# GpSimd for the low parts and VectorE for two shift columns in the first norm of a diffusion trunk

**Trace summary.** The page is one execution under the profiler, slowest core; times in us unless marked ns, Lnnn a source line. Parts: engine busy times, 40 slices in busy tenths (PEclk is TensorE's granted clock), DMA queues, the critical chain, the costliest instruction groups (busy, mean ns, idle before and its releaser), DMA issues.

```text
span 1906.4 us, 27997 instructions
## 1 busy us (share of the span) xinstructions
PE 1864.8 (98%) x10208; PEld 1607.7 (84%) x10208; DVE 1156.6 (61%) x1854; ACT 680.1 (36%) x1144; POOL 149.7 (8%) x228
## 2 busy tenths in 40 slices
PE   8999999999989999999999999999999999989997
PEld 6888888898966888888889888888898999978886
DVE  7877772355477487777325887742263435666764
ACT  4332222233368333232223323222243322545552
POOL 0010000100301210000000010000000000010000
PEclk9999999999999999999999999999999999989999
DMA  8466643334510255665333565633353220545554
GB/s 319 153 202 196 197 149 100 92 115 151 150 46 1 67 167 192 195 196 184 92 91 119 174 213 187 193 97 104 91 171 106 89 88 23 177 155 176 189 169 127
DMA packets 81884, 271.82 MB, mean 143 GB/s; under 512 B 9489, under 2 KB 14865, under 8 KB 81809
## 3 DMA queue, kind: packets, MB, share of 16 engines
q1 hardware_dynamic: 62354, 201.58, 32.4%
q0 software_dynamic: 19456, 69.22, 12.0%
HBM read 267.62 MB, written 1.05 MB: 141 GB/s over the span
## 4 chain that ended last, share of the span: by engine, by line
PE 91%; DVE 5%; issue 2%; ACT 1%; DMA 0%; POOL 0%; POOLq 0%; SPq 0%; DVEq 0%; ACTq 0%
PE pt L1366 20%; PE pt L1369 19%; PE pt L1367 19%; PE pt L1341 7%; PE pt L1340 3%; PE pt L1613 2%; PE pt L1615 2%; PE pt L1614 2%; PE pt L1510 2%; PE pt L1743 2%; PE pt L1745 2%; PE pt L1744 2%; PE pt L1681 1%; PE pt L1514 1%; PE pt L1439 1%
## 5 line engine op out<-in xcount | busy, mean ns | idle before, releaser
L828 DVE TENSOR_TENSOR wl<-raw,wh 128x1024 fp32r<-128x1024 f32 (+2 forms) x394 | 432.2, 1136 | 477.0 <-ACT wh L558 473.0
L1366 PE MATMUL pt<-xh,wh 128*128 128x512 f32 (+1 forms) x1312 | 494.3, 377 | 0.1
L1367 PE MATMUL pt<-xh,wl 128*128 128x512 f32 (+1 forms) x1312 | 493.7, 376 | 0.0
L1369 PE MATMUL pt<-xl,wh 128*128 128x512 f32 (+1 forms) x1312 | 492.3, 376 | 0.0
L558 ACT CAST wh<-raw 128x1024 fp32r<-128x1024 f32 (+2 forms) x394 | 364.3, 970 | 237.6 <-PE pt L1369 148.7
L840 DVE CUSTOM_DVE_ANT_0 pt<-modw,raw 128x1024 f32<-128x1024 f32 x256 | 305.6, 1253 | 13.9 <-DMA modw<-in_mod_rows 13.9
L1369 PEld LDWEIGHTS pt<-xl,wh 128*128 128x128 f32 x1312 | 247.0, 188 | 45.0
L1366 PEld LDWEIGHTS pt<-xh,wh 128*128 128x128 f32 x1312 | 247.0, 188 | 44.8 <-issue 0.3
L1367 PEld LDWEIGHTS pt<-xh,wl 128*128 128x128 f32 x1312 | 247.0, 188 | 44.6
L1366 PE MATMUL pt<-uh,wh 128*128 128x512 f32 x396 | 154.1, 389 | 0.0
L1367 PE MATMUL pt<-uh,wl 128*128 128x512 f32 x396 | 154.1, 389 | 0.0
(11 more groups left out here) (202 smaller groups left out, 2693.9 us busy)
## 6 DMA issues: line engine op xcount, KB each, us to landing
raw<-in_ffn_w SPq DMA_DIRECT2D x238, 512.0 KB, 3.9
modw<-in_mod_rows POOLq DMA_DIRECT2D x128, 512.0 KB, 4.5
raw<-in_ret_w_in SPq DMA_DIRECT2D x48, 512.0 KB, 4.3
raw<-in_diff_w_in SPq DMA_DIRECT2D x24, 512.0 KB, 4.4
raw<-in_ffn_w SPq DMA_DIRECT2D x32, 256.0 KB, 3.8
raw<-in_ret_w_out SPq DMA_DIRECT2D x16, 512.0 KB, 4.1
region<-in_mod_rows SPq DMA_DIRECT2D x8, 512.0 KB, 14.3
region<-in_mod_start SPq DMA_DIRECT2D x8, 512.0 KB, 15.2
```

The lines of the kernel that those rows point to most:

```text
L828: nc.vector.tensor_tensor(flat(wl[:, s, cut]), raw[:, raw_slot(late, s, p), 0:part_rows * CW], flat(wh[:, s, cut].bitcast(F32)), ALU.subtr ...
L1366: nc.tensor.matmul(bank, w_hi[:, k, cut], hi(k), start=a, stop=False)
L1367: nc.tensor.matmul(bank, w_lo[:, k, cut], hi(k), start=False, stop=False)
L1369: return nc.tensor.matmul(bank, w_hi[:, k, cut], lo(k), start=False, stop=b)
```

**Timings so far.**

| what | value |
|---|---|
| median time | 1907.8 us |
| span of the profiled execution | 1906.4 us |
| TensorE busy, share of the span | 98% |
| VectorE, ScalarE, GpSimd busy | 61%, 36%, 8% |
| TensorE's share of the chain that ended last | 91% |
| granted TensorE clock over the span | 0.995 |
| granted clock from 40 to 50 us, and in each other slice of 10 us from 0 to 110 us | 0.83, and 1.00 |
| the first norm's products on TensorE | 24.46 us to 61.85 us |
| first row sum of `late_unit` | 61.43 us |
| first product of gate and up (L1109), which waits for that unit in VectorE's order | 66.12 us |
| first fetches' rows on their way, issue to landing (up to 70 us) | 3.9 us |

**Task.**

```python
def _rms(x, eps=NORM_EPS):
    xf = x.astype(jnp.float32)
    return (xf * lax.rsqrt(jnp.mean(xf * xf, axis=-1, keepdims=True) + eps)).astype(x.dtype)

def _modulate(h, shift, scale):
    return _rms(h) * (1.0 + scale) + shift

def _swiglu(h, w13, w2):
    a, b = jnp.split(h @ w13, 2, axis=-1)
    return (jax.nn.silu(a) * b) @ w2

# in reference(), for each layer i
ml = _split_mod(silu(c) @ mod_w[i] + mod_b[i])          # nine vectors of 1024
h = h + 0.5 * ml[2] * _swiglu(_modulate(h, ml[0], ml[1]), ffn1_w13[i], ffn1_w2[i])
...
```

**Change tried.** GpSimd does the eight subtractions that VectorE did, in the same order and into the same tiles. The shift columns of tiles 3 and 6 are made by VectorE as row sums, two each, in `start_products`, and no longer by TensorE; their matrix comes in the layout of the scale rows.

```diff
-START_ROW_SHIFTS = ()
+START_ROW_SHIFTS = (3, 6)
 START_ROWS = [(part, d) for d in range(DT) for part in ("scale", "shift") if part == "scale" or d in START_ROW_SHIFTS]
 START_MADE = [("shift", d) for d in range(DT) if d not in START_ROW_SHIFTS]
@@ GpSimd
                     root(0, slice(0, TT))
+                    for k in range(DT):
+
+                        pool.wait_ge(affine, 2 * (k + 1))
+                        nc.gpsimd.tensor_tensor(xl[:, k, :], tmp[:, k % 4, :], xh[:, k, :].bitcast(F32),
+                                                ALU.subtract).then_inc(x_ready, 1)
@@ VectorE
-                    def start_lo(k):
-                        dve.wait_ge(affine, 2 * (k + 1))
-                        nc.vector.tensor_tensor(xl[:, k, :], tmp[:, k % 4, :], xh[:, k, :].bitcast(F32),
-                                                ALU.subtract).then_inc(x_ready, 1)
@@
                     for k in range(1, DT):
                         start_shift(k)
-                        start_lo(k - 1)
                         if k == 3:
                             start_pieces(1)
@@
-                    start_lo(DT - 1)
                     extra_rest(1)
```

**Forecast.** TensorE and VectorE were taken to bound the work in turn from 24 to 62 us. Products 2.5 to 3 us earlier, mostly given back to the late fetch, left about 1 us: 1906.8 us, range 1903.6 to 1910.8.

**After the run.** New time over old: 1.0020, so close to no change.

The changed kernel takes 1911.8 us (median of 13 runs, 1910.4 to 1913.3) against 1907.8 us before: the ratio is 1.0020, with a 95% interval of 1.0012 to 1.0027. It is slower by 4.0 us. The profiled execution after the change took 1913.25 us, its span is 1911.6 us.

A forecast was written before the change was run, and what follows sets the result against it.

The forecast's parts named there:

- VectorE gains nothing in sum: First norm, 24 to 62 us: eight low parts leave VectorE (4.8 us), four row sums of 1.14 us come (4.6 us).
- A low part on GpSimd takes 1.3 us, hidden by TensorE's eight high products: First norm: each low part takes 0.7 us more than on VectorE, mostly hidden by TensorE's products except at the last tiles.
- The norm's products end near 59 us: End of the first norm: products end near 59 in place of 61.85 us, 2.5 to 3 us earlier.
- The clock as the way to slower: Tiles 4 to 7 and behind the stall: short waits lower the clock, 1.5 us a tile; slower by over 0.2%, chance 0.13.
- The late fetch takes most of the gain back; TensorE stalls 1.4 us: Behind the norm: fetches issued near 58, not 39.1 us, delay the weight's low part to 71.4 us; at most 1.5 us gained.

**Why the prediction was wrong.**

The prediction was 1906.8 us (1903.6 to 1910.8); 1911.8 us were measured. The main cause of the measured outcome: four added row sums made VectorE the engine that sets the pace in the first norm, and there each of GpSimd's subtractions held it up by about 1 us more, since in each meeting traced here the two engines did not work at the same time when both read their operands from SBUF, the on-chip memory. Take away either and the loss is gone: with TensorE making all shift columns again and GpSimd keeping the low parts the kernel took 1907.4 us, and with the row sums kept but GpSimd only writing zeros in place of subtracting it took 1907.5 us, both against 1908.1 us for the kernel before on the same chip. Leaving the low parts on VectorE is no way out: with the row sums added and the low parts left there the kernel took 1914.7 us, since two low parts then stood behind four row sums each and TensorE waited 2.3 us for either.

**"VectorE gains nothing in sum" (4.8 us off, 4.6 us on).** This step failed; it put the cost of GpSimd's work to VectorE at nothing. The low parts did leave, and the row sums took 1.14 us each where they ran undisturbed, but VectorE was charged 7.4 us more by eight instructions that met a subtraction of GpSimd (four row sums that took 2.3 in place of 1.2 us, three scale columns that took 1.1 to 1.2 in place of 0.2 us, and a weight low part that took 1.5 in place of 1.2 us). Five of them, 5.2 us, lie between 32 and 60 us, where VectorE set the pace. From the shift column of tile 2 to that of tile 7 VectorE took 27.6 us; without the reads of GpSimd it took 22.4 us, and with the reads but without the row sums 23.4 us. In the changed kernel it had no idle time left there: the chain that ended last stays on VectorE from 32 to 60 us. The Trainium skill states this in "SBUF — State Buffer", section "Who interferes with whom": a VectorE instruction with two SBUF inputs contends with a GpSimd instruction that reads SBUF, not with one that only writes, and the loser waits for the whole instruction. The traces agree: the row sum took 2.29 us beside a subtraction and 1.22 us beside a write.

The trace of before had shown it. VectorE's and GpSimd's timelines before the change, at a later stage:

```profile
633.17 3.28 DVE L828 TENSOR_TENSOR wl<-raw,wh 128x1024 fp32r<-128x1024 f32 x2 [1.64 <-ACT wh L558]
...
631.50 2.73 POOL L491 TENSOR_TENSOR tmp<-tmp 128x512 f32<-128x512 f32 x2 [10.45 <-ACT tmp L565]
```

Two weight low parts took 3.28 us here beside GpSimd's adds, and 2.36 us at 69.03 us, where GpSimd was idle. The prediction took GpSimd's 1.3 us from such an add and did not look at what VectorE was doing meanwhile.

**"A low part on GpSimd takes 1.3 us, hidden by TensorE's eight high products."** Half right. Alone it takes 1.28 us. Three of the eight took 2.3 us, since they first waited for a row sum of VectorE, and one of them, that of tile 5, was TensorE's longest wait of the stage (1.16 us).

**"The norm's products end near 59 us."** They end at 64.9 us. The forecast would have held without the exclusion: with GpSimd only writing they end at 59.75 us. TensorE's balance from before to after, over the stage: 3.4 us less work for two columns, 1.7 us more of waits (2.3 against 0.6), 3.3 us more at half clock, and 0.7 us since the half clock at the beginning of the stage lasted longer, 2.3 us in all of the 2.8 us measured. The beginning of the stage differed by as much among the other kernels, so the 0.7 us cannot be put down to the change. The clock term is worked out from the granted clock: 0.87 over 24 to 64 us is 10.4 us at half clock, before 0.96 is 3.2 us, and each us there gives up 0.46 us (0.23 against 0.43 us a product). It is an upper bound where TensorE would have waited anyhow.

**The clock as the way to slower, "about 1912 us".** The prediction priced three tiles at half clock at 1.5 us each and as much again for a stall behind the norm, and gave 0.13 to a loss of over 0.2%, the bound at which the measured one lies. Three tiles did run at half clock, and short waits went ahead of it as named; what made the waits was missed. That the sum came to 1912 us as well is partly luck: the stall behind the norm was 0.3 us, the granted clock from 64 to 80 us was 1.00, and by the balance above the half clock cost the stage 3.3 us more in place of 4.5 us. With low parts on GpSimd alone TensorE has no wait between 24.9 and 60.5 us, and the granted clock is 1.00; with the row sums alone it waits twice for 2.3 us, and the clock is 0.85 and 0.76. These go together in all the kernels run here; no run changed the clock by itself.

**"The late fetch takes most of the gain back; TensorE stalls 1.4 us."** The mechanism is right. In the whole change TensorE waited only 0.3 us there, since it came late itself, and with the fetch issued early the kernel took 1911.5 us, 3.4 us above the kernel before on its chip in place of 4.0 us. The sum in the prediction is 0.5 us short as written: 58 us, 1.2 us of issue, 3.9 us of landing and 4.7 us for the unit's row sums make 67.8 us and not 67.3 us. Measured with the whole change, the unit was done 8.7 us after the issue began (63.40 to 72.12 us), which from 58 us would be 66.7 us. Where the stage was shorter it bit: with row sums for one tile only the norm's products end at 61.8 us, TensorE waits 2.1 us for the weight behind the fetch, and the kernel takes 1911.0 us. From the start of the issue to the first row sum it took 6.0 us there, against 4.0 us with the whole change and the 5.1 us assumed.

**What stays open.** At the first product of the fourth weight chunk the whole change is 3.4 us behind the kernel before, and at 272 us 3.5 us. The profiled execution is 5.2 us behind at the end; the medians are 4.0 us apart. From 540 to 556 us the granted clock was 0.89 after the change and 1.00 before; the other kernels looked at there had 0.89 to 0.92, so the 0.9 us lost there is rather luck of the one profiled execution of before. GpSimd's instructions are 4.4 us behind from 570 to 1707 us and 5.2 us at 1902 us; what loses these last 0.8 us is open. Open too is whether the half clock would have come without the waits, and whether it is the read alone in GpSimd's subtraction that stops VectorE.

**What to carry to other kernels.**

Before work moves from VectorE to GpSimd, look in the timeline for a place where both already work on SBUF operands, and price the move with the stretch that is seen there: here it cost VectorE 1.0 to 1.1 us a meeting for the 0.6 us that each low part had cost it. That was free while VectorE had idle time (1907.4 us) and dear once it had none (1911.8 us). Count instructions of one engine not only in sum but in order: a result that another engine waits for must not stand behind a long run of work whose own result is needed later (the same instructions in another order were 4 us apart). A balance of busy times that comes out even says nothing where the engine of the larger load also sets the pace, and when a change drops work from TensorE, ask whether what is left still keeps it free of waits.

**What the runs showed of the hardware.**

- VectorE and GpSimd took turns in the first norm when both read SBUF, whichever came first: a subtraction of GpSimd entered 1.1 us before the end of a row sum took 2.3 us, and the next row sum 2.3 us. Beside two writes of GpSimd the row sum took 1.22 us.
- So it was for very small instructions: a scale column of 128x2 elements took 1.23 us beside a subtraction (0.23 us alone). Beside a write it took 0.45 us, and the next instruction was not delayed.
- Five waits of TensorE of 0.2 to 1.2 us went with 10.4 us at half clock (granted clock 0.87) in 40 us of the first norm; with the low parts on GpSimd alone the same stage, with all its shift columns of two-column products but no waits, had a granted clock of 1.00, and products 0.23 us apart from 32 us on.
